# Attention probabilities transposed by DMA instead of TensorE, with part of the fp16 split on GpSimd

## The diff under test

Probabilities are split into float16 halves while they are still rows (queries on partitions), in two parts: columns 0 to 1023 and 1024 to 2303. ScalarE writes the high halves; GpSimd subtracts for the low half of the first part and VectorE for the second. The sync queue then issues one transposing DMA for each part, from SBUF to SBUF, both halves of the part together. The split buffers are single, the turned ones double; the value product of a step is done two steps later. The exponentials are three instructions of 1024, 1024 and 256 columns instead of five. The value product is three matmuls of 128 columns for each block of keys instead of one of 256 and one of 128, so no separate low output is added. The loads of a head's weights move from the sync queue to GpSimd's.

```diff
+PARTS = ((0, 2), (2, NS))
+EXPS = ((0, 2), (2, 4), (4, NS))
...
-        pT = [sb(f"pT{s}", [P, KT, P], F16) for s in ("hi", "lo")]
-        o_lo = sb("o_lo", [P, VD])
+        split = [sb(f"split{i}", [P, 2, k1 - k0], F16) for i, (k0, k1) in enumerate(cols)]
+        pT = [[sb(f"pT{i}_{b}", [P, 2 * n, P], F16) for b in range(2)] for i, n in enumerate(tiles)]
...
         @block.sync
+            def turn(h, i, par):
+                st = h * NT + 2 * i + par
+                for part in range(2):
+                    wait_alone(sp, o_full, st + 1, sp_passed)
+                    wait_alone(sp, lo_ready[part], st + 2, sp_passed)
+                    sp.dma_start_transpose(pT[part][par][:, :, :], split[part][:, :, :].rearrange("p a n -> p (a n)")).then_inc(
+                        pT_in[part][par], 16)
...
+                with sp.Fori(1, HALF_NT) as i:
+                    for par in range(2):
+                        turn(h, i, par)
+                        store(h, 2 * i + par - 2)
...
         @block.gpsimd
+            def low_half(st):
+                wait_alone(pool, hi_ready[0], st + 1, pool_passed)
+                pool.tensor_tensor(split[0][:, 1, :], prob[:, cols[0][0]:cols[0][1]], split[0][:, 0, :], ALU.subtract).then_inc(lo_ready[0], 1)
...
         @block.scalar
+            def high_half(part, turned):
+                if turned is not None:
+                    act.wait_ge(*turned)
+                act.activation(split[part][:, 0, :], prob[:, cols[part][0]:cols[part][1]], ACT.Copy).then_inc(hi_ready[part], 1)
+            def step(h, i, par, first=False):
+                st = h * NT + 2 * i + par
+                before = None if first else 16 * (h * HALF_NT + i + par)
+                act.wait_ge(max_ready, st + 1)
+                act.wait_ge(lo_ready[0], st + 1)
+                exp(0)
+                act.wait_ge(lo_ready[1], st + 1)
+                exp(1)
+                act.wait_ge(s_free, (st + 1) * NE + 1)
+                high_half(0, None if first else (pT_in[0][1 - par], before))
+                exp(2)
+                act.wait_ge(s_free, (st + 2) * NE)
+                high_half(1, None if first else (pT_in[1][1 - par], before))
...
         @block.vector
+            def low_half(st):
+                dve.wait_ge(hi_ready[1], st + 1)
+                dve.tensor_tensor(split[1][:, 1, :], prob[:, cols[1][0]:cols[1][1]], split[1][:, 0, :], ALU.subtract).then_inc(lo_ready[1], 1)
...
+            def step_of(h, i, par, old=True, out=True):
+                st = h * NT + 2 * i + par
+                chunk_max(st, 0)
+                for c in range(1, NS):
+                    if c == NS - 1 and old:
+                        inverse(st - 1, 1 - par)
                     chunk_max(st, c)
+                row_max()
+                if old:
+                    low_half(st - 1)
+                if out:
+                    output(st - 2, par)
...
         @block.tensor
-            def transpose_probs(n, c):
...
-                    ins = pe.transpose(tb[c % 2][:, i * P:(i + 1) * P], prob[:, k0 + i * P:k0 + (i + 1) * P], ident[:, :])
...
+            def output(h, i, par):
+                turned = 16 * (h * HALF_NT + i)
+                pe.wait_ge(o_ready, h * NT + 2 * i + par - 1)
...
+                for part, (c0, _) in enumerate(PARTS):
+                    pe.wait_ge(pT_in[part][par], turned)
+                    n = tiles[part]
+                    for j in range(n):
+                        key = c0 * KPB + j
+                        ins = three_pass(pe, o_ps[:, 0:VD], [pT[part][par][:, a * n + j, :] for a in range(2)],
+                                         [v[:, key, a, :] for a in range(2)], key == 0, key == KT - 1)
                 ins.then_inc(o_full, 1)
...
+                with pe.Fori(1, HALF_NT) as i:
+                    for par in range(2):
+                        scores(h, i, par)
+                        output(h, i, par)
```

More of the change, by code:

```diff
@@ L729 @@
 KPB = BANK // P
+PARTS = ((0, 2), (2, NS))
+EXPS = ((0, 2), (2, 4), (4, NS))
+NE = len(EXPS)
 def attend(nc, io, keep):
@@ L744, in attend @@
         sem = lambda name: ctx.enter_context(nc.semaphore(f"attend_{name}"))
-        cqT, ckvT, krT, qrT, ident = keep["cqT"], keep["ckvT"], keep["krT"], keep["qrT"], keep["ident"]
+        cqT, ckvT, krT, qrT = keep["cqT"], keep["ckvT"], keep["krT"], keep["qrT"]
         NW = RC + 2 * KC
@@ L755, in attend @@
         prob = sb("prob", [P, KEYS])
-        pT = [sb(f"pT{s}", [P, KT, P], F16) for s in ("hi", "lo")]
-        o_lo = sb("o_lo", [P, VD])
+        cols = [(SB[a][0], SB[b - 1][0] + SB[b - 1][1]) for a, b in PARTS]
+        tiles = [(k1 - k0) // P for k0, k1 in cols]
+        split = [sb(f"split{i}", [P, 2, k1 - k0], F16) for i, (k0, k1) in enumerate(cols)]
+        pT = [[sb(f"pT{i}_{b}", [P, 2 * n, P], F16) for b in range(2)] for i, n in enumerate(tiles)]
         o_out = sb("o_out", [P, VD])
@@ L760, in attend @@
         neg_max = sb("neg_max", [P, 2])
-        rsum = sb("rsum", [P, NS])
-        inv = sb("inv", [P, 2])
+        rsum = sb("rsum", [P, NE])
+        inv = sb("inv", [P, 4])
         s_ps = ctx.enter_context(nc.psum_tensor("attend_s_ps", [P, NS, BANK], F32))
@@ L777, in attend @@
         max_ready = sem("max_ready")
+        hi_ready = [sem(f"hi_ready{i}") for i in range(2)]
+        lo_ready = [sem(f"lo_ready{i}") for i in range(2)]
+        pT_in = [[sem(f"pT_in{i}_{b}") for b in range(2)] for i in range(2)]
         inv_ready = sem("inv_ready")
         o_full = sem("o_full")
-        o_lo_ready = sem("o_lo_ready")
         o_ready = sem("o_ready")
@@ L783, in attend @@
         sp_passed = sem("sp_passed2")
+        pool_passed = sem("pool_passed2")
         QKF = QB + NS
[L789 to L799, removed]
+        FILLS = QKF + NS
+        LAST = HEADS - 1
+        END = HEADS * NT
+        HALF_NT = NT // 2
         def w_o_chunk(part, h):
             return w_o[part][:, ds(h, 1), :].rearrange("p a n -> p (a n)") if not isinstance(h, int) else w_o[part][:, h, :]
-        END_FILL = PER * HEADS - NS
-        LAST = HEADS - 1
         block = ctx.enter_context(nc.Block())
@@ L811, in _, with store, head @@
             sp.sem_inc(o_stored, 1)
+            def turn(h, i, par):
[5 more added lines that the diff above has]
+                        pT_in[part][par], 16)
+            def store(h, t):
+                rows = ds(t * P, P) if not isinstance(t, int) else slice(t * P, t * P + P)
+                cols = ds(h * VD, VD) if not isinstance(h, int) else slice(h * VD, h * VD + VD)
+                wait_alone(sp, o_ready, h * NT + t + 2, sp_passed)
+                sp.dma_start(io["attn"][rows, cols], o_out[:, :]).then_inc(o_stored, 16)
+            def head(h, first=False):
+                for par in range(2):
+                    turn(h, 0, par)
+                    if not first:
+                        store(h - 1, NT - 2 + par)
+                with sp.Fori(1, HALF_NT) as i:
+                    for par in range(2):
+                        turn(h, i, par)
+                        store(h, 2 * i + par - 2)
+            head(0, first=True)
+            with sp.Fori(1, HEADS) as h:
+                head(h)
+            for par in range(2):
+                store(HEADS - 1, NT - 2 + par)
+            sp.wait_ge(o_stored, 16 * END + 1)
+        @block.gpsimd
+        def _(pool):
             def load(h):
@@ L816, in load @@
                     src = src[ds(h, 1)] if not isinstance(h, int) else src[h:h + 1]
-                    sp.dma_start(dst, src.rearrange("a (k p) n -> p (a k) n", p=P)).then_inc(w_in, 16)
+                    pool.dma_start(dst, src.rearrange("a (k p) n -> p (a k) n", p=P)).then_inc(w_in, 16)
                 rows = ds(h * P, P) if not isinstance(h, int) else slice(h * P, h * P + P)
-                sp.dma_start(w_o_raw[:, :], io["w_o"][rows, :]).then_inc(w_in, 16)
+                pool.dma_start(w_o_raw[:, :], io["w_o"][rows, :]).then_inc(w_in, 16)
             load(0)
-            sp.wait_ge(w_ready, 2)
+            pool.sem_inc(lo_ready[0], 1)
+            pool.wait_ge(w_ready, 2)
             load(1)
[L825 to L831, removed]
+            def low_half(st):
+                wait_alone(pool, hi_ready[0], st + 1, pool_passed)
+                pool.tensor_tensor(split[0][:, 1, :], prob[:, cols[0][0]:cols[0][1]], split[0][:, 0, :], ALU.subtract).then_inc(lo_ready[0], 1)
+            with pool.Fori(0, HEADS - 2) as h:
+                for t in range(2):
+                    low_half(h * NT + t)
+                wait_alone(pool, w_ready, 2 * h + 4, pool_passed)
                 load(h + 2)
[L833 to L836, removed]
+                with pool.Fori(2, NT) as t:
+                    low_half(h * NT + t)
+            with pool.Fori((HEADS - 2) * NT, END) as st:
+                low_half(st)
         @block.scalar
@@ L840, in _, with fill @@
             act.preload_act_table(ACT.Exp)
```

(187 more changed lines are left out.)

7 lines of the change are left out of this document (removed).

## The computation

```python
scale = (MLA_NOPE + MLA_ROPE) ** -0.5
def attend(qn, qr, kn_, kr_, v_):
    s = (jnp.einsum('bqhd,bkhd->bhqk', qn, kn_) + jnp.einsum('bqhd,bkd->bhqk', qr, kr_)) * scale
    return jnp.einsum('bhqk,bkhd->bqhd', softmax_f32(s, v_.dtype), v_)
def block(i):                     # QBLK = 128 queries at a time
    sl = lambda a: lax.dynamic_slice_in_dim(a, i * QBLK, QBLK, 1)
    return attend(sl(qn_l), sl(qr_l), kn, kr, v)
```

## Where the time went without the edit

| | |
|---|---|
| median of the runs | 3164.32 us |
| span of the profiled execution | 3165.2 us |
| granted TensorE clock, mean over the span | 0.950 |
| TensorE matmul busy | 2820.8 us (89%) |
| VectorE busy | 1968.5 us (62%) |
| ScalarE busy | 1644.1 us (52%) |
| GpSimd busy | 259.6 us (8%) |

### One profiled run, no edit

How to read it: one execution, slowest core, us unless ns; L and a number is a source line. 1 busy time by engine, 2 the same in 40 slices (tenths; PEclk the granted TensorE clock), 3 DMA queues, 4 the chain that set the end, 5 groups by cost and what they waited for, 6 DMA issues and landing times. The chain is left out here.

```text
span 3165.2 us, 59022 instructions
## 1 busy us (share of the span) xinstructions
PE 2820.8 (89%) x19498; PEld 1853.7 (59%) x19499; DVE 1968.5 (62%) x3332; ACT 1644.1 (52%) x3211; POOL 259.6 (8%) x279
## 2 busy tenths in 40 slices
PE   7899699999999999999999979983999899999860
PEld 2455377676767767676776745552565555555540
DVE  3666466665656666565666644446755678567739
ACT  4566366565656656565665632223544556545534
POOL 0000000000000000000000000203211224122310
PEclk9899899999999999999999989986999999999985
DMA  6322000000000000000000043545976889778839
GB/s 224 120 80 80 27 19 7 19 7 17 7 5 19 7 18 7 17 7 5 7 6 5 7 154 129 115 123 190 336 250 223 294 299 363 261 265 300 327 116 369
DMA packets 175132, 382.10 MB, mean 121 GB/s; under 512 B 19800, under 2 KB 45784, under 8 KB 175072
## 3 DMA queue, kind: packets, MB, share of 16 engines
q1 hardware_dynamic: 158640, 331.13, 29.7%
q0 software_dynamic: 16448, 50.43, 4.4%
HBM read 323.26 MB, written 58.77 MB: 121 GB/s over the span
## 5 line engine op out<-in xcount | busy, mean ns | idle before, releaser
L946 DVE TENSOR_REDUCE attend_mx<-attend_s_ps 128x1 f32<-128x512 f32 (+1 forms) x640 | 403.9, 631 | 282.3 <-PE attend_s_ps L1068 282.3
L847 ACT ACTIVATE attend_pThi<-attend_tp 128x512 f16<-128x512 f32 (+1 forms) x640 | 354.8, 554 | 371.9 <-PE attend_tp L1074 371.2
L867 ACT ACTIVATE attend_prob<-attend_s_ps,attend_neg_max 128x512 f32<-128x512 f32 (+1 forms) x640 | 402.9, 645 | 124.1 <-DVE attend_neg_max L953 124.1
L920 DVE TENSOR_TENSOR attend_pTlo<-attend_tp,attend_pThi 128x512 f16<-128x512 f32 (+1 forms) x640 | 406.5, 635 | 77.8 <-ACT attend_pThi L847 77.6
L1083 PE MATMUL attend_o_ps<-attend_v,attend_pThi 128*128 128x256 f16 x2304 | 393.9, 273 | 0.0
L1085 PE MATMUL attend_o_ps<-attend_v,attend_pTlo 128*128 128x128 f16 x2304 | 387.1, 219 | 0.0
L1074 PE MATMUL attend_tp<-ident,attend_prob 128*128 128x128 f32 x2304 | 357.7, 273 | 15.9 <-DVE attend_pTlo L920 14.1
L1074 PEld LDWEIGHTS attend_tp<-ident,attend_prob 128*128 128x128 f32 x2304 | 285.4, 141 | 123.2 <-DVE attend_pTlo L920 23.4
L1083 PEld LDWEIGHTS attend_o_ps<-attend_v,attend_pThi 128*128 128x128 f16 x2304 | 225.4, 98 | 24.7
L1062 PE MATMUL attend_s_ps<-attend_kThi,attend_qThi 128*128 128x512 f16 (+1 forms) x640 | 229.0, 358 | 9.3 <-DVE attend_kTlo L922 9.3
L1064 PE MATMUL attend_s_ps<-attend_kThi,attend_qTlo 128*128 128x512 f16 (+1 forms) x640 | 228.9, 358 | 0.0
(11 more groups left out here) (283 smaller groups left out, 5596.7 us busy)
## 6 DMA issues: line engine op xcount, KB each, us to landing
shared<-in_w_up SPq DMA_DIRECT2D x64, 1024.0 KB, 7.4
down_raw<-in_w_down SPq DMA_DIRECT2D x64, 1024.0 KB, 7.8
shared<-in_w_gate SPq DMA_DIRECT2D x32, 1024.0 KB, 8.1
gate_raw<-in_w_gate SPq DMA_DIRECT2D x32, 1024.0 KB, 9.1
shared<-in_mod_w SPq DMA_DIRECT2D x8, 2048.0 KB, 7.9
project_x_t<-in_xc SPq DMA_DIRECT2D x9, 1024.0 KB, 8.4
attn<-attend_o_out SPq DMA_DIRECT2D x128, 64.0 KB, 1.6
route_at<-attn SPq DMA_DIRECT2D x16, 512.0 KB, 3.9
```

The lines of the kernel that those rows point to most:

```text
L847: act.activation(dst, src, ACT.Copy, scale=scale).then_inc(b_copied, 1)
L867: act.activation(prob[:, k0:k0 + w], s_ps[:, c, 0:w], ACT.Exp, bias=neg_max[:, 1:2], scale=SOFTMAX_SCALE, accum_out=rsum[:, c:c + 1]).then ...
L920: ins = dve.tensor_tensor(lo, src, hi, ALU.subtract)
L946: step.did(dve.tensor_reduce(mx[:, c:c + 1], s_ps[:, c, 0:SB[c][1]], AX.X, ALU.max))
```

## Measured

The kernel now needs 4.1% more time.

The changed kernel takes 3296.91 us, median of four runs (3294.86 to 3300.37), against 3164.51 us; the ratio is 1.0413 with a 95% interval of 1.0394 to 1.0432. It is slower by 132 us.

The account below looks back on a forecast made before the run. TensorE was taken as the limit: 9.80 us a step less 1.97 us gives 7.83 us, or 2912 us in all; about 50 us lost in the split-buffer loop led to 2965 us, range 2890 to 3230 us.

Parts of the forecast that it names:

- What the change takes off TensorE: Attention step: 18 transposes leave TensorE, saving 1.97 us; 9.80 us falls to about 7.83 us, 252 us over 128 steps.
- The load of the other engines: Attention step: ScalarE about 5.2 us, at most 6.2; VectorE loses 1024 columns to GpSimd; both stay under 7.8 us.
- Some contention between GpSimd and VectorE: Split-buffer loop: with this and a transpose half as slow again as a load, 6.2 us reaches about 8.2 us.
- The wait from the last score to the first exponential: Attention step: 1.5 us, plus about 1.1 us for a 1024-column exponential, both covered by the 2.97 us value product.
- the list of what may bind instead: Attention step: other possible limits, namely ScalarE and VectorE loads, exponential latency, and the 6.2 to 8.2 us split-buffer loop.
- the loop of copy, subtraction and landing through the single split buffer: Attention step: about 6.2 us, 8.2 us with slower transposes and contention; 0.4 us lost a step, about 50 us in all.
- The rival that it named: DMA transposes at a third of load rate or less, serial in one queue: step about 11 us, 3320 us; slower 0.28.

## Afterwards

### Why the prediction was wrong

**The main cause.** The change made the kernel slower, 3296.91 against 3164.51 us, because the store of each output was issued on the sync queue behind the second transposing DMA. Its issue alone holds the queue 3.1 us, after a wait for VectorE's subtraction. The output had a single buffer, and VectorE waited for that store ahead of the next maxima, 664.4 us in all. Subtraction, issue, store, output, maxima and subtraction again closed a loop that set the step at 10.48 us, where it had been 9.80 us. With the store alone issued between the two transposes the kernel took 2996.17 us. With two output buffers and the store left where it was, it took 3004.8 us. Either cut turns a loss of 4% into a gain of 5%.

**What the change takes off TensorE: right.** The forecast was 9.80 us a step less 1.97 us of transposes, 7.83 us. With the loop cut the step measured 7.88 us, TensorE busy all of it. The three matmuls of 128 columns cost what the pair of 256 and 128 columns had cost. In the changed kernel itself this gain was there and unused: 10.48 us a step hold about 7.9 us of work and 2.6 us of idle time. (Its windows show 8.22 us as busy, with modelled ends of matmuls. From first start to last start the scores took 1097.69 to 1102.45 and the value product 1103.65 to 1106.62, and with one more interval each that is 7.9 us.)

**The load of the other engines: right.** ScalarE was forecast at about 5.2 us a step and is busy 5.08; VectorE was to stay under 7.8 us and is busy 5.1. Some contention between GpSimd and VectorE was allowed for as well. GpSimd's subtraction takes 2.12 us of the step, and VectorE's takes 1.48 to 1.49 us in all four kernels with the new split, but in the steps the two do not run at the same time, so this says nothing on contention. Only once, at 1614.09 us of the kernel with the store moved and two split buffers, did they overlap, for 0.52 us, and there VectorE's took 1.87 us.

**The wait from the last score to the first exponential: wrong in the changed kernel.** It was put at 1.5 us and was to hide, with a first exponential of 1.1 us, behind the value product. TensorE waited 161.9 us in all for exponentials, since VectorE began the maxima late. With the loop cut by moving the store it waited 14.6 us.

**The step that failed: the list of what may bind instead.** It named the loads of the engines, the latency of the exponentials and the loop of copy, subtraction and landing through the single split buffer. It had no line for the stores in the sync queue, which works in order. The rival that it named had both transposes in that queue one after the other, but no store behind them. Yet the diff shows the store issued behind both transposes and the output ahead of the next maxima, and the kernel had one output buffer, whose last store VectorE waits for. Measured in one step of the changed kernel, that chain is subtraction 1.5, issue 3.1 and 0.5 to the store, store 1.7, and output to the next row maximum 3.8 us: 10.6 us in all. The issue time had no row in the trace of before, but the order of the links could be read.

**The loop that was named: its length right, its price misplaced.** This is the loop of copy, subtraction and landing through the single split buffer. Its landing of 640 KB was put at 5.1 us at the slower end and measured 4.9 us. The loop was put at about 8.2 us and so at 0.4 us of every step, 50 us in all. It measured 7.89 us with the store moved, which is TensorE's own length, so the steps lose nothing. The single split buffer costs 45 us all the same, for the most part at the boundaries between heads, where the queries, keys and values of the next head are made: with a second one, on top of the moved store, the kernel took 2951.52 us, and the step stayed at 7.88 us. That this size came near the 50 us forecast is luck.

**The way to the other side: near in time, wrong in cause.** The forecast named one way for the change to lose. It said that the DMA engines would turn the data so slowly that a step became 11 us and the kernel 3320 us. The time came close to 3297 us, but the same two transposes in the same queue fit a step of 7.88 us once the store was moved. In the changed kernel the DMA engines are busy 0.61 of a 10.72 us step, 6.5 us. Without the loop the forecast of 2965 us would have missed the measured 2996.17 us by 31 us.

**What is left** between the kernel with the store moved and two split buffers and the 2912 us that TensorE's work alone had given can be read in its profiled execution, of 2943.7 us. The boundaries take 29.1 us against 26.5 us in the kernel before (18 us in seven), the first output comes 5 us later, and the step gives back 1.92 us rather than 1.97 us and is counted 127 times rather than 128 (8 us). That is about the whole of it. That the subtraction on GpSimd is worth something was not tried by itself.

### What to carry to other kernels

A DMA queue that works in order is an engine like the others: write its program down with the waits and issue times in it, and look for loops that pass through it, above all where a small store stands behind a large transfer that waits for its own producer. A buffer that is single and reached by an in-order engine ahead of its critical work closes such a loop; a second buffer or a move in the queue opens it, and each should be tried alone. When a change takes work off the limiting engine and the time rises, the group with the largest new wait names the link, here 664.4 us ahead of an output that takes 0.35 us.

### What the runs showed of the hardware

- The issue of a transposing DMA takes long on the sync queue: in the changed kernel a median of 1.8 us for 512 KB (1.3 to 2.2) and 3.1 us for 640 KB (2.9 to 4.1), against 0.34 us for a plain store of 64 KB. With the store moved between the two transposes its own issue rose to a median of 0.72 us. The Trainium skill, DMA: Bandwidth & Descriptors, Issuing engines are not separate DMA queues, calls the time to initiate a DMA "usually small relative to the DMA itself"; for the 640 KB transposes the trace does not agree, 3.1 us of issue within a median of 4.9 us to landing.
- Turning costs the DMA engines about twice the time of a load. In the step of 10.72 us they moved 116 GB/s at a busy share of 0.61, which is 190 GB/s while busy; the last slice of the page of the changed kernel, plain loads and stores, has 371 GB/s at a share of 0.9 or more. The Trainium skill, DMA: Bandwidth & Descriptors, Latency and other measured facts, gives 261 GB/s for a transpose with a non-contiguous middle dimension and about 350 to 400 GB/s for a contiguous one; the measured rate of this one is lower than either, and the measurement decides.
- TensorE's granted clock fell in a long wait. At a head boundary of the changed kernel TensorE stood 6.47 us for VectorE's values, from 1202.1 to 1208.55. The end of this wait and the stretch behind it have these rows (the same columns, the granted clock ahead of the DMA share):

```profile
1206.00:1208.50 2.50, 0.00 (x0) 0.00 (x0) 1.04 (x3) 2.24 (x3) 0.00 (x0) 0.73 0.80 152
1208.50:1212.50 4.00, 3.95 (x38) 3.95 (x39) 1.13 (x2) 0.60 (x1) 0.00 (x0) 0.50 0.19 36
```

A granted clock of 0.50 is the 1.2 GHz level. Matmuls of 128 columns start 0.107 us apart there, against 0.056 us at 1.00. From 1202 to 1206 us and from 1214 to 1220 us the clock was 1.00, and over eleven steps of one head (1050.66 to 1165.99 us), with two waits in each (0.93 and 1.59 us in the one shown), it stayed at 1.00. Between 420 and 1620 us the mean was 1.00 before, 0.97 in the changed kernel, and 0.99 with both the store moved and two split buffers.
